# HGRN heads: fewer key columns per level, the norm by one product with Ln and Exp, the meta update over 128 rows

**Trace summary.** The page is one execution under the profiler, slowest core; times in us unless marked ns, Lnnn a source line. Parts: engine busy times, 40 slices in busy tenths (PEclk is TensorE's granted clock), DMA queues, the critical chain, the costliest instruction groups (busy, mean ns, idle before and its releaser), DMA issues.

```text
span 1932.9 us, 27329 instructions
## 1 busy us (share of the span) xinstructions
PE 1825.1 (94%) x9412; PEld 1403.6 (73%) x9412; DVE 1621.4 (84%) x1574; ACT 1138.6 (59%) x867; POOL 217.3 (11%) x173
## 2 busy tenths in 40 slices
PE   4999999999888958999999999999999999999993
PEld 4999999989757846777777777777777777777761
DVE  4588888988877467898998998998998998998974
ACT  4543445444334116777777777777777777777751
POOL 1000000000000020112112111121121121121110
PEclk8999999999899968999999999999999999999997
DMA  3322222222124157999999999999999999999935
GB/s 106 88 77 65 76 65 76 76 66 75 66 75 154 66 219 290 367 360 370 369 359 372 355 367 370 360 364 373 359 368 363 362 361 382 359 365 370 363 126 235
DMA packets 169024, 485.01 MB, mean 251 GB/s; under 512 B 12137, under 2 KB 94057, under 8 KB 135392
## 3 DMA queue, kind: packets, MB, share of 16 engines
q1 hardware_dynamic: 161248, 465.71, 65.8%
q0 software_dynamic: 7744, 18.89, 2.9%
HBM read 476.16 MB, written 16.78 MB: 255 GB/s over the span
## 4 chain that ended last, share of the span: by engine, by line
PE 92%; DVE 3%; DMA 2%; ACT 1%; issue 1%; SPq 0%; POOL 0%; POOLq 0%; ACTq 0%; DVEq 0%
PE ps L546 19%; PE ps L780 18%; PE ps L781 18%; PE ps L782 18%; PE ps L649 4%; PE ps L509 3%; PE ps L555 3%; PE ps L790 2%; DMA chosen_outputs<-y_rows 1%; PE ps L707 1%; PE ps L805 1%; PE ps L709 1%; PE ps L708 1%; DMA param_rows<-in_lb_logits_dram 1%; PE ps L673 0%
## 5 line engine op out<-in xcount | busy, mean ns | idle before, releaser
L1551 DVE TENSOR_TENSOR weights_lo<-raw_weights,weights_hi 128x2048 fp32r<-128x2048 f32 x384 | 870.8, 2287 | 110.3 <-ACT weights_hi L1053 105.8
L1053 ACT ACTIVATE weights_hi<-raw_weights 128x2048 fp32r<-128x2048 f32 x384 | 736.4, 1919 | 282.5 <-PE ps L782 282.5
L780 PE MATMUL ps<-weights_hi,expert_rows_t_hi 128*96 128x512 f32 x1024 | 403.7, 394 | 0.0
L781 PE MATMUL ps<-weights_lo,expert_rows_t_hi 128*96 128x512 f32 x1024 | 401.8, 392 | 0.0
L782 PE MATMUL ps<-weights_hi,expert_rows_t_lo 128*96 128x512 f32 x1024 | 401.7, 392 | 0.0
L782 PEld LDWEIGHTS ps<-weights_hi,expert_rows_t_lo 128*96 128x96 f32 x1024 | 165.6, 162 | 70.6 <-issue 0.2
L781 PEld LDWEIGHTS ps<-weights_lo,expert_rows_t_hi 128*96 128x96 f32 x1024 | 165.8, 162 | 68.5
L780 PEld LDWEIGHTS ps<-weights_hi,expert_rows_t_hi 128*96 128x96 f32 x1024 | 165.8, 162 | 68.5
L546 PE MATMUL ps<-u_hi,mixer_weights_hi 128*128 128x264 f32 (+1 forms) x768 | 208.7, 326 | 5.6 <-DVE mixer_weights_lo L1306 5.6
L546 PE MATMUL ps<-u_lo,mixer_weights_hi 128*128 128x264 f32 (+1 forms) x768 | 205.7, 322 | 0.0
L546 PE MATMUL ps<-u_hi,mixer_weights_lo 128*128 128x264 f32 (+1 forms) x768 | 205.5, 322 | 0.0
(11 more groups left out here) (254 smaller groups left out, 2184.8 us busy)
## 6 DMA issues: line engine op xcount, KB each, us to landing
raw_weights<-in_w_gate_up_dram SPq DMA_DIRECT2D x256, 1024.0 KB, 7.0
raw_weights<-in_w_down_dram SPq DMA_DIRECT2D x128, 1024.0 KB, 7.2
mixer_weights<-in_w_in_dram SPq DMA_DIRECT2D x64, 512.0 KB, 4.0
mixer_weights<-in_w_rnn_out_dram SPq DMA_DIRECT2D x8, 512.0 KB, 3.7
w_o_half<-in_w_o_dram SPq DMA_DIRECT2D x2, 2048.0 KB, 8.7
mixer_weights<-in_w_conv_out_dram SPq DMA_DIRECT2D x8, 512.0 KB, 3.8
chosen_outputs<-y_rows SPq DMA_DIRECT2D x4, 1024.0 KB, 13.1
chosen_outputs<-y_rows SPq DMA_DIRECT2D x2, 2048.0 KB, 14.7
```

The source lines that it names most:

```text
L780: mm(out, lhsT=hi[:, k, 0:SLOTS], rhs=w_hi[:, s % SPL, w], start=False, stop=False)
L781: mm(out, lhsT=hi[:, k, 0:SLOTS], rhs=w_lo[s % RAW][:, w], start=False, stop=False)
L1053: A(w_hi[:, s % SPL, :], raw[s % RAW][:], ACT.Copy).then_inc(sem("hi_done"), 1)
L1551: TT(w_lo[s % RAW][:], raw[s % RAW][:], w_hi[:, s % SPL, :].bitcast(F32), ALU.subtract).then_inc(sem("lo_done"), 1)
```

**Timings so far.**

| what | value |
|---|---|
| time, median of 3 (range) | 1938.9 us (1937.9 to 1940.76) |
| profiled execution, its time / its span | 1935.8 us / 1932.9 us |
| mean granted TensorE clock | 0.972 |
| TensorE busy | 1825.1 us (94%) |
| VectorE busy | 1621.4 us (84%) |
| ScalarE busy | 1138.6 us (59%) |
| one table load of ScalarE in the head loop | 1.283 us |
| the diagonal scale on VectorE, one | 0.692 us |
| the reciprocal on VectorE, one | 0.168 us |

**Computes.**

```python
def hgrn2_chunk_scan(q, k, v, logf):           # chunks of 128, 8 heads, 128x128 state
    ...
    def step(S, inp):
        qc, kc, vc, lfc = inp
        b = jnp.cumsum(lfc, axis=-2)
        inter = jnp.einsum('bhtd,bhdv->bhtv', qc * jnp.exp(b), S)
        diff = b[:, :, :, None, :] - b[:, :, None, :, :]
        decay = jnp.exp(jnp.where(causal, diff, -jnp.inf))
        scores = jnp.einsum('bhtd,bhtsd,bhsd->bhts', qc, decay, kc)
        intra = jnp.einsum('bhts,bhsv->bhtv', scores, vc)
        b_last = b[:, :, -1:, :]
        S_new = jnp.exp(b_last[:, :, 0, :])[..., None] * S + \
            jnp.einsum('bhsd,bhsv->bhdv', kc * jnp.exp(b_last - b), vc)
        return S_new, inter + intra
    ...
def hgrn2_branch(zq, zf, zi, zg, lb, g_onorm, w_out):
    ...
    q = jax.nn.silu(heads(zq))
    f = lbh + (1.0 - lbh) * jax.nn.sigmoid(heads(zf))
    logf = jnp.log(f)
    ...
    k = -jnp.expm1(logf)
    o = hgrn2_chunk_scan(q, k, v, logf)[:, CHUNK_PAD:]
    o = o * lax.rsqrt(jnp.mean(o * o, axis=-1, keepdims=True) + RMS_EPS)
    o = o * g_onorm.reshape(N_RNN_HEADS, RNN_HEAD_DIM)
    o = o.reshape(Bsz, L, D_RNN) * jax.nn.silu(zg)
    return o @ w_out
```

**Change tried.** Each level's score product gets as stationary operand only the first P - min(m, 32) keys of a chunk (96, 96, 112, 120, 124, 126, 127 columns), and the masked copy reads as many rows. At the finest level the keys are k itself, and only the pair differences are kept, so the level tile shrinks from 7 x 512 to 6 x 512 + 256 elements. The norm becomes one product of the squares with a matrix of 1/128, then Ln and Exp with a scale of -0.5 on ScalarE; the four one-column products, the square root, the reciprocal, the diagonal and the spreading product are gone, and the norm product stands ahead of the last unit of the next head. The meta tokens' state update runs over 128 rows whose rest is zero. Some semaphores are shared or renamed (not shown).

```diff
@@ -155,7 +155,7 @@
         u_lo = at("u_lo", [KD, TOK], F32R, U0 + KD * TOK * 4)
 
         cursor[0] = B0
-        D_l = place("level_decay", [NL, SEQ])
+        D_l = place("level_decay", [(NL - 1) * SEQ + SEQ // 2])
         sf = place("sig_f", [TOK])
         lf = place("log_f", [TOK])
         kk = place("k_fm", [TOK])
@@ -175,7 +175,6 @@
         S = place("states", [NT, P])
 
         rs = place("o_squared_then_scale", [SEQ])
-        o_rstd = place("o_rstd", [NT])
         conv_odd = place("conv_odd_taps", [SEQ])
 
         ap_ = place("conv_in", [PADL + TOK])
@@ -260,6 +259,15 @@
 
         def cols(t, h, n=SEQ):
             return t[:, ds(h * n, n)]
+
+        def level(n):
+            return D_l[:, n * SEQ:(n + 1) * SEQ]
+
+        pairs = D_l[:, (NL - 1) * SEQ:].rearrange("p (b m) -> p b m", m=1)
+
+        def level_rows(n):
+
+            return P - min(LEVELS[n], P // 4)
 
         def lvl(t, m):
 
@@ -415,6 +423,8 @@
             g.affine_select(out=tri[:], in_=ones[:], compare_op=ALU.is_gt, fill=0.0, base=0,
                             pattern=[[1, P]], channel_multiplier=-1).then_inc(sem("c_ident"), 1)
             g.memset(ap_[:, 0:PADL], 0.0)
+            g.memset(vt[:, 0, :], 0.0)
+            g.memset(kt[:, 0, :], 0.0).then_inc(sem("c_rows"), 1)
             g.memset(ST[:], 0.0)
             g.memset(keep[:], 1.0).then_inc(sem("c_keep"), 1)
             pool.wait_ge(sem("c_keep"), 1)
@@ -551,10 +561,15 @@
             def scores(g, n, bank, signal):
 
                 for c in range(NT):
-                    keys = D_l[:, n, c * P:(c + 1) * P]
-                    last = mm(SC[bank][:, (n % 2) * 256 + c * 64:(n % 2) * 256 + (c + 1) * 64].rearrange(
+                    rows = level_rows(n)
+                    if n < NL - 1:
+                        both_of = level(n)[:, c * P:(c + 1) * P]
+                        keys, queries = both_of[:, 0:rows], lvl(both_of, LEVELS[n])[:, :, 1, :]
+                    else:
+                        keys, queries = kk[:, META + c * P:META + c * P + rows], pairs[:, c * 64:(c + 1) * 64, :]
+                    last = mm(SC[bank][0:rows, (n % 2) * 256 + c * 64:(n % 2) * 256 + (c + 1) * 64].rearrange(
                                   "p (b m) -> p b m", m=LEVELS[n]),
-                              lhsT=keys, rhs=lvl(keys, LEVELS[n])[:, :, 1, :], start=True, stop=True)
+                              lhsT=keys, rhs=queries, start=True, stop=True)
                 if signal:
                     last.then_inc(sem("scores_done"), 1)
 
@@ -582,7 +597,7 @@
                     last.then_inc(sem("scores_done"), 1)
                 if s == 2:
                     pe.wait_ge(sem("kt_ready"), g + 1)
-                    mm(HB[0][:, 0:P], lhsT=kt[0:META, 0, :], rhs=vt[0:META, 0, :], start=True, stop=True)
+                    mm(HB[0][:, 0:P], lhsT=kt[:, 0, :], rhs=vt[:, 0, :], start=True, stop=True)
                     for c in range(1, NT):
                         last = mm(HB[0][:, c * P:(c + 1) * P], lhsT=kt[:, c, :], rhs=vt[:, c, :],
                                   start=True, stop=True)
@@ -608,14 +623,7 @@
                     last.then_inc(sem("o_done"), 1)
                 if s == 6:
                     pe.wait_ge(sem("sqo_ready"), g + 1)
-                    for c in range(NT):
-                        last = mm(SC[1][:, c:c + 1], lhsT=rs[:, c * P:(c + 1) * P], rhs=ones_h[:, 0:1],
-                                  start=True, stop=True)
-                    last.then_inc(sem("norm_done"), 1)
-                if s == 7:
-
-                    pe.wait_ge(sem("rs_ready"), 2 * g + 2)
-                    mm(SC[1], lhsT=ones[:], rhs=rs[:], start=True, stop=True).then_inc(sem("norm_done"), 1)
+                    mm(SC[1], lhsT=ones_h[:], rhs=rs[:], start=True, stop=True).then_inc(sem("norm_done"), 1)
 
             pe.wait_ge(sem("u_lo_ready"), NT + 1)
             for u in range(NU):
@@ -626,7 +634,7 @@
                     z_unit(h, u)
                     if 0 < u + 1 < 4:
                         stage(h - 1, u + 1)
-                    if u in (5, 6, 7):
+                    if u in (5, 6):
                         stage(h - 1, u)
 
             def output_tile(n, j, hi, lo, ks):
@@ -663,7 +671,6 @@
             stage(HEADS - 1, 5)
             stage(HEADS - 1, 6)
             output_tile(0, 3, r_hi, r_lo, before)
-            stage(HEADS - 1, 7)
             for j in range(4):
                 output_tile(0, j, r_hi, r_lo, [KD - 1])
 
@@ -868,6 +875,7 @@
                 A(rstd[0:n, i:i + 1], ss[0:n, i:i + 1], ACT.Sqrt, bias=eps_rms[0:n, :]).then_inc(sem("x_root"), 1)
 
             act.wait_ge(sem("c_ones"), 4)
+            act.wait_ge(sem("c_rows"), 1)
             for i in range(NT + 1):
                 src, n = (x_sb[:, i, :], P) if i < NT else (m_sb[0:META, :], META)
                 act.wait_ge(x_landed[i], 16)
@@ -925,8 +933,10 @@
                 A(kt[:, 1:4, :], HB[1][:, P:].rearrange("p (c n) -> p c n", c=3), ACT.Copy).then_inc(sem("kt_ready"), 1)
 
             def root_o(g):
-                act.wait_ge(sem("norm_done"), 2 * g + 1)
-                A(o_rstd[:], SC[1][:, 0:NT], ACT.Sqrt, bias=eps_rms[:]).then_inc(sem("rs_root"), 1)
+                act.wait_ge(sem("norm_done"), g + 1)
+                A(rs[:], SC[1], ACT.Ln, bias=eps_rms[:]).then_inc(sem("rs_log"), 1)
+                act.wait_ge(sem("rs_log"), g + 1)
+                A(rs[:], rs[:], ACT.Exp, scale=-0.5).then_inc(sem("rs_ready"), 1)
 
             def square_o(g):
                 act.wait_ge(sem("o_done"), g + 1)
@@ -1218,13 +1228,14 @@
                 chunks = bb[:, META:META + 3 * P].rearrange("p (c n) -> p c n", c=3)
                 TT(ke[:, META:].rearrange("p (c n) -> p c n", c=3), chunks[:, :, P - 1:P].to_broadcast([P, 3, P]),
                    chunks, ALU.subtract).then_inc(sem("ke_diff"), 1)
-                for n, m in enumerate(LEVELS):
-                    b, d = lvl(bb[:, META:TOK], m), lvl(D_l[:, n, :], m)
+                for n, m in enumerate(LEVELS[:-1]):
+                    b, d = lvl(bb[:, META:TOK], m), lvl(level(n), m)
 
                     ref = b[:, :, 0, m - 1:m].to_broadcast([P, SEQ // (2 * m), m])
                     TT(d[:, :, 0, :], ref, b[:, :, 0, :], ALU.subtract)
-                    last = TT(d[:, :, 1, :], b[:, :, 1, :], ref, ALU.subtract)
-                last.then_inc(sem("level_diff"), 1)
+                    TT(d[:, :, 1, :], b[:, :, 1, :], ref, ALU.subtract)
+                b = lvl(bb[:, META:TOK], 1)
+                TT(pairs, b[:, :, 1, :], b[:, :, 0, :], ALU.subtract).then_inc(sem("level_diff"), 1)
 
             def decayed(g):
 
@@ -1234,11 +1245,11 @@
 
             def levels_decayed(g):
                 dve.wait_ge(sem("el_ready"), g + 1)
-                for n, m in enumerate(LEVELS):
-                    d = lvl(D_l[:, n, :], m)
+                for n, m in enumerate(LEVELS[:-1]):
+                    d = lvl(level(n), m)
                     TT(d[:, :, 0, :], d[:, :, 0, :], lvl(kk[:, META:TOK], m)[:, :, 0, :], ALU.mult)
-                    last = TT(d[:, :, 1, :], d[:, :, 1, :], lvl(qq[:], m)[:, :, 1, :], ALU.mult)
-                last.then_inc(sem("kq_ready"), 1)
+                    TT(d[:, :, 1, :], d[:, :, 1, :], lvl(qq[:], m)[:, :, 1, :], ALU.mult)
+                TT(pairs, pairs, lvl(qq[:], 1)[:, :, 1, :], ALU.mult).then_inc(sem("kq_ready"), 1)
 
             def conv_taps(g, t0, t1):
 
@@ -1263,12 +1274,12 @@
                 wait_alone(dve, sem("scores_done"), 5 * g + step)
                 for n in levels:
                     wait_alone(dve, sem("level_taken"), (NL + 1) * g + n + 1)
-                    m = LEVELS[n]
-                    st = ST[:].rearrange("p c (b two m) -> p c b two m", two=2, m=m)[:, :, :, 1, :]
-                    mask = masks[:, n, :].rearrange("p (b m) -> p b m", m=m).bitcast(U32)
+                    m, rows = LEVELS[n], level_rows(n)
+                    st = ST[0:rows].rearrange("p c (b two m) -> p c b two m", two=2, m=m)[:, :, :, 1, :]
+                    mask = masks[0:rows, n, :].rearrange("p (b m) -> p b m", m=m).bitcast(U32)
                     dve.copy_predicated(
-                        st, mask.unsqueeze(1).to_broadcast([P, NT, P // (2 * m), m]),
-                        SC[bank][:, (n % 2) * 256:(n % 2 + 1) * 256].rearrange(
+                        st, mask.unsqueeze(1).to_broadcast([rows, NT, P // (2 * m), m]),
+                        SC[bank][0:rows, (n % 2) * 256:(n % 2 + 1) * 256].rearrange(
                             "p (c b m) -> p c b m", c=NT, m=m)).then_inc(sem("level_taken"), 1)
 
             def states(g):
@@ -1285,18 +1296,10 @@
                 dve.copy_predicated(ST[:], ident[:].bitcast(U32).unsqueeze(1).to_broadcast([P, NT, P]),
                                     SC[1].rearrange("p (c n) -> p c n", c=NT)).then_inc(sem("level_taken"), 1)
 
-            def norm_scale(g):
-
-                dve.wait_ge(sem("rs_root"), g + 1)
```

(26 more changed lines are left out.)

**Predicted.** The prediction took TensorE to bound the head loop, so only what it is spared counts there. Levels 5.7, norm 7.5 and last head 4 summed to 17 us less, giving 1922 us, range 1914 to 1930.

**Outcome.** The edit saved 0.97% of the run time.

The changed kernel takes 1919.86 us (median of 4 runs, 1918.07 to 1921.63) against 1938.72 us (4 runs, 1937.9 to 1940.76): a ratio of 0.9903, 95% interval 0.9891 to 0.9915, or 18.9 us less. Its profiled execution took 1918.07 us, with a span of 1916.3 us, 16.6 us under the span of before.

What follows compares the result with a forecast made beforehand.

Steps and rivals of the forecast that it cites:

- TensorE bounds the loop, so only its work counts: Head loop: TensorE is busy for all of a 60.00 us stretch, so only what it is spared counts.
- VectorE's work was to fall by about 1.7 us per head: Head loop: VectorE loses the diagonal scale, reciprocal and some level passes, about 1.7 us per head, hidden.
- Levels: Level score products, eight heads: weight loads shorter by 95 columns in 8 records each, 0.7 us per head, 5.7 in all.
- The norm: Norm on TensorE: four one-column products with eight records go, full-width product stays; 0.94 us per head, 7.5 in all.
- 4 us in the last head for waits behind an output tile: Last head: VectorE's 3.1 us and TensorE's 3.0 us waits mostly go, with Ln and Exp beside the tile; 4 us.
- perhaps one more table load per head: ScalarE: two full-width functions and perhaps one more table load per head, for which it has the room.
- Padding the meta update to 128 rows: Meta tokens' state update in each head: running it over 128 rows was counted as nothing.
- Sum: Whole kernel: 5.7 + 7.5 + 4 = 17 us less.
- The other side: Whole kernel: strongest way to a slower result, giving 1945 us; chance of slower by over 0.2% 0.03.
- products with unusual numbers of columns: TensorE: products with an odd number of columns could cost more than shorter loads save, say 0.1 us in 224.
- a stalled last head: Last head: the longer ScalarE chain could stall it; with the odd-column cost, giving 1945 us.

Runs made afterwards that it cites:

- the run with 64 columns: The changed kernel with only 64 keys as stationary columns at the level of 64, where it takes 96; 1922.93 us, ratio 0.9925.

**Why the prediction was right in its total and wrong in one term.**

The forecast was 1922 us (1914 to 1930) from a sum of 17 us less, and the kernel took 1919.86, against 1938.72 before. The main cause of the measured 18.9 us is that TensorE, which is busy without a gap for the whole head loop (396.59 of 396.59 us before, 383.92 of 383.92 after), has 1.88 us less to do in each head (58.61 to 56.73 us), 12.7 us by the trace up to the last head. The norm is the largest part of it: with the old norm alone put back the kernel took 1931.08 us and 57.61 us per head.

**TensorE bounds the loop, so only its work counts.** Right. In a stretch of 60 us of the loop it was busy for 60.00 before and after, and ScalarE's rise from 27.68 to 31.21 us cost nothing there. VectorE's work was to fall by about 1.7 us per head, hidden; it fell from 353.68 to 342.68 us over the loop, 1.6 us per head. With all key columns back but VectorE's shorter work kept, the period rose by 0.60 us, about what the first four levels' products grew (0.56).

**Levels: loads of fewer key columns, counted as 0.7 us per head and 5.7 in all.** Right in mechanism, mis-sized. Putting all 128 columns back cost 0.60 us per head, 4.2 us over the seven heads of the loop; the 5.7 counted eight heads. The count took 0.94 ns per column from the loads of another product; the level loads themselves go from 192 ns at 128 columns to 165 at 96 and 137 at 64, 0.84 to 0.86 ns per column, and 0.60 us over 95 columns in 8 records is 0.79. The Trainium skill, page "TensorE: Matmul & The Clock Gate", section "LDWEIGHTS (loading the stationary operand)", has a load take about the number of columns divided by 1.2 ns, whatever the rows, which is 0.83 ns per column. The trace agrees in the slope, and not in the length of one load: that gives 107 ns for 128 columns, and the trace has 192. The pace of the load-bound records before the change was 45.4 us for 392, 0.116 us each.

**The norm: the four one-column products go, counted as 0.94 us per head, 7.5 in all, plus 4 us in the last head for waits behind an output tile.** Right in mechanism, mis-sized. With the old norm put back a head took 0.88 us more, 6.2 us in the seven heads of the loop; the 7.5 counted an eighth head, which is the last one, where TensorE waits. In the last head the norm was worth 2.9 us instead of 4, and the whole head 2.7. From the square of its output to the mean of the convolution it took 17.1 us in the two kernels with the old norm and 14.2 in the four with the new one. Before, the spreading product stood behind 4.89 us of output-tile products (the chain that ended last, start, us, what):

```profile
529.62 4.89 PE ps L649 x21
534.51 0.87 PE ps L618 x2
```

Ln and Exp run beside that tile, but each comes with a table load of 1.28 us where the square root had one, and all four stand in the chain. The changed kernel's last head:

```profile
515.19 0.60 ACT o_squared_then_scale L943
515.80 1.28 ACT L937
517.10 0.69 ACT o_squared_then_scale L937
517.80 1.28 ACT L939
519.10 0.64 ACT o_squared_then_scale L939
519.76 0.70 DVE o_squared_then_scale L1302
520.49 0.76 DVE rnn_fm L1304
```

From the square to the normed output it is 6.1 us (515.19 to 521.25); before it was 9.0 (527.91 to 536.89). So one more table load, 1.28 us, is by estimate the size of what is missing from the 4 us; a kernel with one load for both was not run. That ScalarE gets perhaps one more table load per head was right (seven loads for six), that it has the room was true of the loop only. ScalarE's longer work for the head before also delays the last head's keys: the sigmoid of the output gate starts at 480.02 us, with its own load behind the Exp, and TensorE waits 3.6 us for k_decayed where it waited 2.4, so the 12.9 us by which this head's first transposes came earlier (492.23 to 479.36) are 11.7 at the transposes of k (495.38 to 483.64). Before, that sigmoid began 0.66 us ahead of those first transposes (491.57), and now it begins 0.66 us behind them.

**Padding the meta update to 128 rows, counted as nothing.** This step failed, and no reason had been given for it. With the update over 16 rows put back, a head took 57.12 us instead of 56.73: 0.39 us per head, 2.7 us in the loop, a fifth of the loop's gain. A hint was in the trace of before: 3.4 us for 14 records of the 16-row product beside 6.5 us for 42 over 128 rows, 0.24 us against 0.15 each. The loads around the small product did not run ahead: the next product pair started 0.75 us behind the last projection pair, against 0.46.
**Sum.** The parts, by periods over seven heads and by the traces, are 6.2 (norm) + 4.2 (levels) + 2.7 (padding) in the loop, 2.7 in the last head and about 1 behind it that was not traced to a cause, 16.8 together against 16.6 us of spans. That the forecast 17 was met is in part luck: the levels, the norm and the last head were set too high by 4.1 us together, and the padding, set to nothing, and the 1 us made up for it. The medians' 18.9 us (16.5 to 21.1 by the interval of the ratio) are 2 us more than that, which is less than what the clock in the last head (3 us) and the time from the mix to the end (4 us) differ by between traces.

**The other side: products with unusual numbers of columns costing 0.1 us each, and a stalled last head.** Neither came. Loads of 127, 126 and 124 columns took 191, 190 and 187 ns, on the line from 128, and a head got shorter by what the columns saved. The first would have come at 64 columns, though smaller: a head took 0.10 us longer in spite of loads of 137 ns. The last head got 2.7 us shorter.

**What to carry to other kernels.**

Where TensorE runs without a gap and a product moves few columns, its price is the weight load: cut the stationary columns, but only to 96 here and not to 64, and pad a product with few rows to the full 128 if it stands between full ones. Judge such a change by the period between two starts of the same instruction, which repeated here to 0.01 us once the loop had run for a head (the changed kernel's first took 57.00 us), and not by busy times of groups, which count the overlap at each change of form twice. An operation on an engine with room is free in the loop and not in the last iteration, where it stands in the chain with its table loads.

**What the runs showed of the hardware that was not expected.**

**Ln and Exp next to each other took two table loads.** ScalarE at the norm of the last head that is made in the loop, changed kernel, in order of time:

```profile
473.83 1.28 ACT L937 ACT_TABLE_LOAD   x1
475.12 0.69 ACT L937 ACTIVATE o_squared_then_scale<-ps,eps_rms 128x512 f32<-128x512 f32 x1
475.83 1.28 ACT L939 ACT_TABLE_LOAD   x1
477.12 0.63 ACT L939 ACTIVATE o_squared_then_scale<-o_squared_then_scale 128x512 f32<-128x512 f32 x1
```

Each load is 1.28 us. The Trainium skill, page "ScalarE: Activation LUTs", section "Table sets: the hidden batching unit", names a set that holds both functions and counts one load for ln followed by exp; in this kernel's trace there are two, and the measurement decides. Whether one would do here was not tried. The same page of the Trainium skill, section "What ACT_TABLE_LOAD costs", has the load at about 1283 ns, as the trace does, and adds a drain to each switch, 2.66 us together; here Ln ends at 475.81 and Exp begins at 477.12, so a switch cost 1.31 us, and the measurement decides.

**The last head's length depends on where the clock falls.** In the head loop TensorE never idles and its granted clock is 1.00 (2.4 GHz) in all six traces. In the changed kernel's last head it waits, 3.6 us for k_decayed and 1.6 and 1.9 us behind it, and the granted clock falls to the lower level (1.2 GHz) for part of the time. In the changed kernel the fall lay on the level products and the output tile behind them, in the run with 64 columns it came earlier, ahead of them. Three stretches of each, from 5 to 20 us behind the v transposes (the stretch, its length, busy us and instructions of PE, PEld, DVE, ACT and POOL, granted clock, DMA share, GB/s), changed kernel and then 64 columns:

```profile
484.36:489.36 5.00, 5.00 (x26) 4.26 (x26) 4.11 (x7) 5.00 (x7) 0.00 (x0) 1.00 0.75 281
489.36:494.36 5.00, 1.82 (x11) 1.16 (x10) 4.19 (x13) 2.24 (x4) 0.00 (x0) 1.00 0.00 0
494.36:499.36 5.00, 4.69 (x31) 4.70 (x32) 5.00 (x9) 0.00 (x0) 0.00 (x0) 0.62 0.00 0
```

```profile
485.88:490.88 5.00, 5.00 (x18) 4.32 (x17) 4.11 (x7) 5.00 (x7) 0.00 (x0) 0.50 0.75 280
490.88:495.88 5.00, 4.25 (x23) 3.44 (x21) 4.20 (x13) 2.24 (x4) 0.00 (x0) 0.98 0.00 0
495.88:500.88 5.00, 4.43 (x38) 4.00 (x39) 5.00 (x9) 0.00 (x0) 0.00 (x0) 1.00 0.00 0
```

From the v transposes to the mean of the convolution the kernels with the new norm took 50.0 us (changed), 50.4 (16 rows), 47.4 (all columns) and 47.2 (64 columns). The last two have the low clock, 0.55 and 0.50, in the stretch from 5 to 10 us, and 1.00 from 15 us on until the convolution's mean. The difference lies ahead of the square (35.8, 36.3, 33.3 and 33.0 us, in the same order); behind it all four take 14.2. The rows fit a simple reading: the early fall makes TensorE slow where it would soon have waited (in the stretch behind, it is busy for 4.25 us instead of 1.82), and the late one where nothing hides it. That is up to 3 us between kernels whose work there differs by less than 1 us, and it is part of why the profiled run with 64 columns has the shortest span (1915.2 us) at a longer period. What sets the place of the fall in one execution stays open; one trace of each kernel doesn't show it.

**The time from the mix to the end differs by 4 us from trace to trace.** From the start of the mix by w_o, through the experts, where all kernels run the same instructions, the six traces took 1298.2 us (before), 1297.8 (changed), 1301.9 (all columns), 1300.8 (16 rows), 1300.9 (old norm) and 1297.6 (64 columns). It may be why putting the columns back cost 6.6 us by the medians and 4.2 us by the periods; its cause stays open. A difference of 3 us in the whole time of this kernel says little; the period of the loop does.
